# Spread entry weights, moving values for the sample, and a tail whose first three gate/up blocks are scaled afterwards

## The edit

The entry norm's weights are loaded as one row of 4 KB in place of a broadcast to 128 partitions; TensorE spreads the row with a column of ones, and ScalarE copies it out ahead of its first square. In the sample's stage the turned probabilities are the still operand and all 512 columns of values move; the sums of all heads are scaled by the inverse of the softmax's total, turned, and each head's own block is copied out, behind the latent heads' products; the scaling of the probabilities goes. In the tail the first three gate/up blocks take `x2` made from rows that have the gain but not the scale of the pre-norm, a column's scale being multiplied into their sums; the others take scaled rows, kept in `oT`. The square sums (folded on GpSimd, multiplied between two gate/up blocks) are made beside these blocks. The closing chunk of a projection finishes its output blocks one after the other, three chunks are split early in place of two, the order of the splits shifts, and both residual halves are added by VectorE.

```diff
+        gain_row, ones_row = a_st[0][0:1, 0:D], sums[2][0:1, 0, :]
+        ones_there, gain_made, gain_there = [k.sem(f"entry_{n}") for n in ("ones_there", "gain_made", "gain_there")]
...
+                sp.dma_start(gain_row, entry_pre.unsqueeze(0)).then_inc(entry_gain_in, 16)
...
-                        sp.dma_start(entry_gain, entry_pre.partition_broadcast(P)).then_inc(entry_gain_in, 16)
...
+                act.wait_ge(gain_made, 1)
+                for h in range(2):
+                    act.activation(entry_gain[:, h * HALF:h * HALF + HALF], bank[:, 2 * h, :], ACT.Copy).then_inc(gain_there, 1)
...
-                        dve.wait_ge(entry_gain_in, 16)
+                        dve.wait_ge(gain_there, 2)
...
+                dve.memset(ones_row, 1.0).then_inc(ones_there, 1)
...
+                pe.wait_ge(entry_gain_in, 16)
+                pe.wait_ge(ones_there, 1)
+                for h in range(2):
+                    last = pe.matmul(bank[:, 2 * h, :], ones_row, gain_row[:, h * HALF:h * HALF + HALF], start=True, stop=True)
+                last.then_inc(gain_made, 1)
...
+        fox_out = bank[:, 1, 0:PAIRS * P].rearrange("p (j n) -> p j n", j=PAIRS)
+        def own_head(e):
+            return [fox_out[e * VD:e * VD + VD, j, (2 * j + e) * SR:(2 * j + e + 1) * SR] for j in range(PAIRS)]
...
-                pe.wait_ge(scaled, 1)
+                pe.wait_ge(exped, 2)
                 p_turn(1)
...
                 pe.wait_ge(p_taken, 2)
-                for j in range(PAIRS):
-                    dst, both = bank[:, 3, j * 2 * SR:(j + 1) * 2 * SR], slice(j * 2 * SR, (j + 1) * 2 * SR)
-                    for r in range(CK):
-                        pe.matmul(dst, fv[:, r, j * P:j * P + P], pT[1][:, r, both], start=r == 0, stop=False)
-                    last = pe.matmul(dst, s["v_rows"][sample, PT, j * P:j * P + P], pTn[1][:, both], start=False, stop=True)
-                last.then_inc(fox_made, 1)
+                for r in range(CK):
+                    pe.matmul(bank[:, 3, :], pT[1][:, r, :], fv[:, r, :], start=r == 0, stop=False)
+                pe.matmul(bank[:, 3, :], pTn[1][:, :], s["v_rows"][sample, PT, :], start=False, stop=True).then_inc(fox_made, 1)
                 pe.wait_ge(latT_taken, 1)
...
                 last.then_inc(mla_made, 1)
+                pe.wait_ge(fox_taken, 1)
+                for j in range(PAIRS):
+                    last = pe.transpose(bank[:, 1, j * P:j * P + P], p_rows[0][:, j * P:j * P + P], ident)
+                last.then_inc(fox_turned, 1)
...
                 act.wait_ge(fox_made, 1)
-                fox = bank[:, 3, 0:PAIRS * 2 * SR].rearrange("p (j n) -> p j n", j=PAIRS)
+                act.wait_ge(inverted, 2)
+                act.activation(p_rows[0][:, 0:FW], bank[:, 3, :], ACT.Copy, scale=inverse[:, 1:2]).then_inc(fox_taken, 1)
+                act.wait_ge(mla_made, 1)
+                copy(oT[:, 0:PAIRS, P:P + SR], bank[:, 6, 0:PAIRS * SR].rearrange("p (j n) -> p j n", j=PAIRS)).then_inc(out_hi, 1)
+                act.wait_ge(fox_turned, 1)
                 for e in range(2):
                     rows = slice(e * VD, e * VD + VD)
-                    copy(oT[rows, PAIRS:2 * PAIRS, P:P + SR], fox[rows, :, e * SR:e * SR + SR]).then_inc(out_hi, 1)
-                act.wait_ge(mla_made, 1)
-                copy(oT[:, 0:PAIRS, P:P + SR], bank[:, 6, 0:PAIRS * SR].rearrange("p (j n) -> p j n", j=PAIRS)).then_inc(out_hi, 1)
+                    for j, src in enumerate(own_head(e)):
+                        last = copy(oT[rows, PAIRS + j, P:P + SR], src)
+                    last.then_inc(out_hi, 1)
...
-                dve.tensor_scalar(p_rows[1][:, :], p_rows[1][:, :], inverse[:, 1:2], None, ALU.mult).then_inc(scaled, 1)
...
-                fox = bank[:, 3, 0:PAIRS * 2 * SR].rearrange("p (j n) -> p j n", j=PAIRS)
                 low = slice(OWN_COLS + P, M2)
+                dve.wait_ge(out_hi, 1)
+                dve.tensor_tensor(oT[:, 0:PAIRS, low], bank[:, 6, 0:PAIRS * SR].rearrange("p (j n) -> p j n", j=PAIRS), plain(oT[:, 0:PAIRS, P:P + SR]), ALU.subtract)
                 for e in range(2):
                     rows = slice(e * VD, e * VD + VD)
-                    dve.wait_ge(out_hi, e + 1)
-                    dve.tensor_tensor(oT[rows, PAIRS:2 * PAIRS, low], fox[rows, :, e * SR:e * SR + SR], plain(oT[rows, PAIRS:2 * PAIRS, P:P + SR]), ALU.subtract)
-                dve.wait_ge(out_hi, 3)
-                dve.tensor_tensor(oT[:, 0:PAIRS, low], bank[:, 6, 0:PAIRS * SR].rearrange("p (j n) -> p j n", j=PAIRS), plain(oT[:, 0:PAIRS, P:P + SR]), ALU.subtract).then_inc(out_lo, 1)
+                    dve.wait_ge(out_hi, 2 + e)
+                    for j, src in enumerate(own_head(e)):
+                        last = dve.tensor_tensor(oT[rows, PAIRS + j, low], src, plain(oT[rows, PAIRS + j, P:P + SR]), ALU.subtract)
+                last.then_inc(out_lo, 1)
...
-EARLY = 2
+EARLY = 3
...
+PRE_BANK = 7
+PRE_SUMS_AT = 3
+UNSCALED = 3
+LEAD_UNTIL = 8
+FOLDED = ((slice(0, 2), slice(2, 4)), (slice(4, 6), slice(6, 8)))
...
-        mix_norm, pre_norm, end_norm = [ColumnNorm(k, n, squares, s["ones"], bank[:, 0, 0:OWN_COLS], f) for n, f in (("mix", 1.0), ("pre", 1.0), ("end", 0.5))]
+        mix_norm, pre_norm, end_norm = [ColumnNorm(k, n, squares, s["ones"], bank[:, b, 0:OWN_COLS], f) for n, b, f in (("mix", 0, 1.0), ("pre", PRE_BANK, 1.0), ("end", 0, 0.5))]
...
                 def rows_of_weights(c, moving, total, first, finish):
-                    for i in range(CHUNK_ROWS):
+                    closing = first + CHUNK_ROWS == total
+                    for i, n in [(i, n) for n in range(KD) for i in range(CHUNK_ROWS)] if closing else [(i, n) for i in range(CHUNK_ROWS) for n in range(KD)]:
                         m = first + i
-                        for n in range(KD):
-                            at = slice(i * D + n * P, i * D + n * P + P)
-                            last = product(bank[:, n, :], w_hi[c % SPLIT_RING][:, at], w_lo[c % SPLIT_RING][:, at], moving[:, m, :], m == 0, m == total - 1)
-                            if m == total - 1:
-                                last.then_inc(finish, 1)
+                        at = slice(i * D + n * P, i * D + n * P + P)
+                        last = product(bank[:, n, :], w_hi[c % SPLIT_RING][:, at], w_lo[c % SPLIT_RING][:, at], moving[:, m, :], m == 0, m == total - 1)
+                        if m == total - 1:
+                            last.then_inc(finish, 1)
                     return last
...
+                def gate_up_part(c, g, u, some):
+                    for kk in some:
+                        if c == GU_AT and g == 0:
+                            pe.wait_ge(x_lo, kk + 1)
+                        if c == GU_AT + UNSCALED and g == 0 and kk % KH == 0:
+                            pe.wait_ge(xn_lo, kk // KH + 1)
+                        at = slice((2 * kk + g) * P, (2 * kk + g + 1) * P)
+                        last = product(bank[:, u % TAIL_BANKS, :], w_hi[c % SPLIT_RING][:, at], w_lo[c % SPLIT_RING][:, at], (x2 if c < GU_AT + UNSCALED else oT)[:, kk, :], kk == 0, kk == KD - 1)
+                        if kk == KD - 1:
+                            last.then_inc(made, 1)
+                def pre_sums():
+                    pe.wait_ge(pooled, len(FOLDED))
+                    for n in (0, 1, KH, KH + 1):
+                        last = pe.matmul(pre_norm.total, s["ones"], squares[:, n, :], start=n == 0, stop=n == KH + 1)
+                    last.then_inc(pre_norm.summed, 1)
...
                 pe.wait_ge(resT_ok, 1)
                 mix_norm.sums(pe)
-                pe.wait_ge(resT_ok, 2)
-                keep_clock(pe, bank[:, 1, 0:M2], oT[:, 0, 0:P], oT[:, 0, :], 38)
-                pre_norm.sums(pe, tuple(range(KH, KD)) + tuple(range(KH)))
-                keep_clock(pe, bank[:, 1, 0:M2], oT[:, 0, 0:P], oT[:, 0, :], 32)
-                for f in range(FC):
+                pe.wait_ge(resT_ok, KD)
+                keep_clock(pe, bank[:, 1, 0:M2], oT[:, 0, 0:P], oT[:, 0, :], 22)
...
+                for some in (range(KH), range(KH, KD)):
+                    for g in range(2):
+                        gate_up_part(GU_AT, g, g, some)
...
+                        if u == PRE_SUMS_AT:
+                            pre_sums()
+                        if u == PRE_BANK:
+                            pe.wait_ge(pre_norm.root_ok, 1)
                         if u >= TAIL_BANKS:
...
+                        gate_up_part(c, g, u, range(KD))
...
                 pe.wait_ge(downT_ok, 2)
-                keep_clock(pe, bank[:, 1, 0:M2], oT[:, 0, 0:P], oT[:, 0, :], 30)
...
-                for c in range(1, OUT_CHUNKS + EARLY):
+                for c in range(1, OUT_CHUNKS + EARLY - 1):
                     split_high(c)
                 act.activation(mix_norm.root[:, 0:1], ident[:, 0:1], ACT.Sqrt)
+                split_high(OUT_CHUNKS + EARLY - 1)
                 for n in range(KD):
```

(148 more changed lines are left out.)

3 lines of the change are left out of this document (1 added, 2 removed).

## The program it belongs to

```python
def _rmsnorm(x, g):
    y = x32 * lax.rsqrt(jnp.mean(x32 * x32, axis=-1, keepdims=True) + EPS)
    return y * g

def _swiglu(x, w_gu, w_down):
    gate, up = jnp.split(x @ w_gu, 2, axis=-1)
    return (jax.nn.silu(gate) * up) @ w_down

# one layer; D_MODEL 1024, D_FF 2816, 1024 prompt rows, 8 streams of 16 rows with 512 cached
h = x + 0.5 * _rmsnorm(_swiglu(_rmsnorm(x, g1_pre), w1_gu, w1_down), g1_post)
mix, rows = _token_mix(_rmsnorm(h, gm_pre), ...)      # latent heads (mla), forgetting heads (fox)
h = h + _rmsnorm(mix, gm_post)
y = h + 0.5 * _rmsnorm(_swiglu(_rmsnorm(h, g2_pre), w2_gu, w2_down), g2_post)

# in _token_mix, the forgetting heads: softmax of scores with the decay, times the values
p = jax.nn.softmax(s, axis=-1)
o_fox = jnp.einsum('bhqk,bkhd->bqhd', p, v)
o = jnp.concatenate([o_mla, o_fox], axis=-1) @ w_out
```

## Where the time went without the edit

| what | value |
|---|---|
| time, median of 3 runs | 1280.01 us (1261.91 to 1326.62) |
| the profiled execution's own time | 1254.26 us |
| its span on the slowest core (core 6) | 1252.5 us |
| spans of the eight cores | 1234.6 to 1252.5 us |
| TensorE busy | 1203.5 us (96%) |
| VectorE, ScalarE, GpSimd busy | 801.7, 556.2, 486.4 us (64%, 44%, 39%) |
| DMA | 179.02 MB, mean 143 GB/s |

### Its profile

The page is one execution under the profiler, slowest core; times in us unless marked ns, Lnnn a source line. Parts: engine busy times, 40 slices in busy tenths (PEclk is TensorE's granted clock), DMA queues, the critical chain, the costliest instruction groups (busy, mean ns, idle before and its releaser), DMA issues. The chain is left out here.

```text
span 1252.5 us, 20735 instructions; the slowest of 8 cores (1234.6 to 1252.5 us)
## 1 busy us (share of the span) xinstructions
PE 1203.5 (96%) x7870; PEld 1122.5 (90%) x7870; DVE 801.7 (64%) x1388; ACT 556.2 (44%) x1069; POOL 486.4 (39%) x332
## 2 busy tenths in 40 slices
PE   3799999999999999999999999999988998999998
PEld 3699999999999999988888888899977876999998
DVE  5886666666666666554556897443857756476673
ACT  6732223232222323233434675434557775455553
POOL 2163535344443534244447751000005122447772
PEclk8799888888888888899999989999989999799999
DMA  7235354444436343587766773040220023589980
GB/s 228 68 123 165 119 181 141 133 155 141 151 115 196 125 136 119 154 239 206 220 198 172 233 230 102 19 126 19 57 80 1 12 87 136 135 212 230 257 279 19
DMA packets 170628, 179.02 MB, mean 143 GB/s; under 512 B 22258, under 2 KB 119874, under 8 KB 170274
## 3 DMA queue, kind: packets, MB, share of 16 engines
q1 hardware_dynamic: 170530, 177.70, 47.2%
HBM read 141.53 MB, written 36.13 MB: 142 GB/s over the span
## 5 line engine op out<-in xcount | busy, mean ns | idle before, releaser
L74 PE MATMUL ffn_bank<-x_hi,ffn_w_w_hi 128*128 128x256 f32 (+1 forms) x1232 | 367.9, 299 | 7.1 <-DVE x_lo L870 7.0
L75 PE MATMUL ffn_bank<-x_lo,ffn_w_w_hi 128*128 128x256 f32 (+1 forms) x1232 | 368.1, 299 | 0.0
L76 PE MATMUL ffn_bank<-x_hi,ffn_w_w_lo 128*128 128x256 f32 (+1 forms) x1232 | 367.3, 298 | 0.0
L74 PEld LDWEIGHTS ffn_bank<-x_hi,ffn_w_w_hi 128*128 128x128 f32 x1232 | 258.5, 210 | 8.3 <-DVE x_lo L870 8.2
L75 PEld LDWEIGHTS ffn_bank<-x_lo,ffn_w_w_hi 128*128 128x128 f32 x1232 | 258.4, 210 | 0.0
L76 PEld LDWEIGHTS ffn_bank<-x_hi,ffn_w_w_lo 128*128 128x128 f32 x1232 | 258.1, 209 | 0.0
L618 POOL TENSOR_TENSOR ffn_w_w_lo<-gu_raw,ffn_w_w_hi 128x512 fp32r<-128x512 f32 x88 | 120.6, 1371 | 146.7 <-ACT ffn_w_w_hi L653 146.7
L639 POOL TENSOR_TENSOR ffn_split_dn_lo<-ffn_in_dn_raw,ffn_split_dn_hi 128x512 fp32r<-128x512 f32 x88 | 126.1, 1437 | 130.9 <-ACT ffn_split_dn_hi L707 130.6
L618 POOL TENSOR_TENSOR ffn_w_w_lo<-ffn_w_s,ffn_w_w_hi 128x512 fp32r<-128x512 f32 x66 | 95.0, 1453 | 144.2 <-ACT ffn_w_w_hi L653 144.2
L74 PE MATMUL ffn_bank<-ffn_split_dn_hi,ffn_split_a_hi 128*128 128x512 f32 x308 | 125.5, 407 | 0.0
L76 PE MATMUL ffn_bank<-ffn_split_dn_hi,ffn_split_a_lo 128*128 128x512 f32 x308 | 125.0, 406 | 0.0
(11 more groups left out here) (468 smaller groups left out, 2623.1 us busy)
## 6 DMA issues: line engine op xcount, KB each, us to landing
gu_raw<-in_w_ffn_gu SPq DMA_DIRECT2D x44, 512.0 KB, 5.7
raw_a_raw<-in_w_ffn_gu SPq DMA_DIRECT2D x28, 512.0 KB, 8.9
ffn_w_w_raw<-in_w_ffn_down SPq DMA_DIRECT2D x11, 1024.0 KB, 5.3
a_rows<-ffn_w_a_st SPq DMA_DIRECT2D x22, 512.0 KB, 2.9
t_rows<-ffn_w_w_raw SPq DMA_DIRECT2D x44, 256.0 KB, 2.7
s_rows<-ffn_w_a_st SPq DMA_DIRECT2D x44, 256.0 KB, 2.8
ffn_in_dn_raw<-in_w_ffn_down SPq DMA_DIRECT2D x44, 256.0 KB, 3.8
ffn_in_dn_raw<-t_rows SPq DMA_DIRECT2D x44, 256.0 KB, 3.9
```

The costliest lines, as they stand in the source:

```text
L74: pe.matmul(out, w_hi, x_hi, start=first, stop=False)
L75: pe.matmul(out, w_hi, x_lo, start=False, stop=False)
L76: return pe.matmul(out, w_lo, x_hi, start=False, stop=last)
```

## Measured

Run time went down by 0.7%.

The changed kernel takes 1250.06 us (median of 5 runs, 1246.85 to 1254.99); the kernel before took 1261.91 us in 5 runs on the same chip. The ratio is 0.993, interval 0.9907 to 0.9953: 0.7% faster, about 8.8 us.

A forecast was written before the change was run, and what follows sets the result against it. Bound by TensorE, 96% busy, with a serial chain counting where the change acts. Terms -8 + 1 - 1.5 - 1 - 1.5 = -11 us take 1280 to 1269; with the profiled 1254, likeliest 1262 us, range 1235 to 1288.

The forecast's parts named there:

- Gap ahead of gate/up: Tail: first gate/up block needs only half the residual, unscaled gain and a split; start about 1101 us, not 1109.0: -8 us.
- Work moved beside gate/up: Gate/up: the square sums' norm runs beside three blocks; its extra VectorE and ScalarE work costs about 1 us.
- The weight stream as the limit: Gate/up: DMA 0.9 busy, weights can't start earlier; with 4 us of small sample operations, 1285 us; no separate chance.
- Sample: Value products: some 9 us become 5 to 10; small operations behind the latent heads add about 2.5; net 1 us less.
- Entry: Kernel start: first normalised row's 2.81 us wait for broadcast weights half recovered, also through 0.5 MB not loaded: -1.5 us.
- End: Kernel end: new order of the closing products and the last residual on VectorE give about 1.5 us.

## Review

### Why the prediction held in direction and size, and which of its terms did not

The forecast was 11 us less, within 2%; measured was a ratio of 0.993 (0.9907 to 0.9953), about 8.8 us less. The time itself, put at 1262 us, came out at 1250.06, inside a range of 53 us (1235 to 1288) that is six times as wide as the change and so tests little. The nearness of 11 and 8.8 is in part luck: gate/up gave back 2.9 us more than forecast, and the sample's stage gained 1.8 us more. The main cause of the gain is the first gate/up product no longer waiting for the pre-norm: between the output projection's last product and the first gate/up product lie 6.69 us in place of 14.84 (medians of the cores), and gate/up gives back 3.9 of these 8.15 us. The sample's stage adds -2.8, the entry -1.35, the end -0.9 us.

- **Gap ahead of gate/up, forecast -8:** measured -8.15. Scale, half of the add and one piece of a split were the right chain to count; with only the tail changed the gap was 6.75 us, with only entry and sample changed 14.98.
- **Work moved beside gate/up, forecast +1:** this is the term that was mis-sized, measured +3.9. The forecast gave the extra work of VectorE and ScalarE a price without saying what would wait for it. A block is the products of one chunk of weights (chunk 7 feeds block 7), which ScalarE first splits into a high part and VectorE and GpSimd into a low part, each engine in a fixed order. Of the 3.9 us, 0.5 go to a block fed in pieces, 1.0 to the square sums' own products, 1.6 to the wait for scaled rows ahead of block 3 (the first that needs them), and the rest to waits for the low parts of chunks 7 and 13 or, on two cores, to one block at a granted clock of 0.5. The wait ahead of block 3 is not the last word: with a fourth unscaled block it went away and gate/up took 94.4 us, since chunk 7's low part was not there and a granted clock of 0.5 followed. Putting ScalarE's copies of the scaled rows ahead of a weight split and the splits one block sooner brought gate/up to 89.9 us; the copies alone gave 92.5 and the splits alone 90.7. So the order is shown as a cause within gate/up; in the total it is not, as the kernel with both orders came to 0.9946 (0.9902 to 0.9991) of the one before. The order is hardly the only cause: the VectorE piece that block 3 waits for took 2.48 us and its twin 0.75, with GpSimd at work beside it, and the 1.7 us between them are more than the wait of 1.4 to 1.5. No run took this hindrance away by itself.
- **The weight stream as the limit (the forecast's way to the other side):** not what ended the waits in gate/up. The DMA share there rose from 0.89 to 0.96 on core 3, but TensorE waited for VectorE's parts of the weights, and ScalarE for VectorE's sums. It does show at the edges: on two cores of the changed kernel the gap ahead of gate/up was 7.2 and 7.6 us in place of 6.7, with ScalarE waiting 2.1 us for a load ahead of its squares; with the splits one block sooner one core took 11.7 us there, with TensorE waiting 3.1 us for the squares behind such a load, and another lost 4 us near the end of gate/up, where ScalarE waited for loads.
- **Sample, forecast -1:** measured -2.8 (and -3.2 on another chip, with entry and sample changed alone). The forecast let the lower clock fall on the new products as on the old ones, "5 to 10 us"; they took 4.68 us on every core, at a granted clock of 1.0; over the whole stage it was 0.92 in place of 0.72 on core 3. With entry and sample changed alone, three cores of eight entered these products at a granted clock of 0.5 and took 5.8 to 6.0 us. That the denser stream keeps the clock is argued from these rows; no run isolates it. The weight loads of this stretch fall from 7.71 to 3.25 us busy there. The Trainium skill, TensorE: Matmul & The Clock Gate, section LDWEIGHTS (loading the stationary operand), has a load's time go by its 128 columns whatever the rows; the trace before agrees, with 0.28 to 0.33 us for a load of 16 rows and 0.29 to 0.33 for one of 128 at the lower clock. The four turns, eight copies and eight differences cost 2.0 us (1069.98 to 1071.96 on core 0), not 2.5, as the copies and differences overlap and take 0.1 us each.
- **Entry, forecast -1.5:** measured -1.35, but not by the step that was named. The first row was to be scaled sooner; it is scaled at 8.95 us in place of 8.57 (medians), because the spreading products run for 3.78 us and ScalarE's copies stand ahead of its first square. Their four records stand 0.85 to 1.0 us apart, those of as many columns in the sample's stage 0.43; a lower clock is the likely reason, but the profile prints a granted clock of 1.00 for that window, so it is not shown. The gain comes with the second row (10.38 in place of 12.36): half a megabyte less is loaded ahead of it. That reason is argued from the traces; the load was not put back alone.
- **End, forecast -1.5 with the closing chunk's order:** -0.9 at the end, nothing at the output projection (17.56 us before and 18.13 after; on another chip 18.32 with the tail changed alone and 18.27 with the tail left as it was).

### What to carry to other kernels

When a norm is taken off a path and put beside the products, write down each engine's order over the next blocks and look for the first operand that then comes late; an engine that is idle on average has no room where its fixed order puts the late piece behind other work, or where another engine holds it up. Removing one wait can be worth nothing, or less, while a second stands close behind it, so test both together. Where the spread between cores exceeds the effect, compare stages within the traces.

### What the hardware showed

- Gaps of TensorE of 1.4 to 1.8 us were followed, on some cores and not on others, by a granted clock of 0.5: after the 1.4 to 1.5 us ahead of block 3 two cores of eight ran a block in 5.5 us in place of 3.95; with ScalarE's copies of the scaled rows moved ahead of a weight split, after 1.6 to 1.8 us ahead of block 7, six ran it in 5.6 us and one in 7.1.
- VectorE's elementwise operations with two operands in SBUF stretched while GpSimd worked: a 128x144 product took 1.80 us beside a GpSimd operation of 1.86 and 0.31 without one; the 128x1280 low part 3.12 us in place of 1.48. VectorE's busy time in gate/up grew by 22.8 us on core 3 (108 to 127 records), and 13.8 us of that are the 22 products of gate and up sums, which took 7.6 us before and 21.4 after. The Trainium skill, SBUF — State Buffer, section Who interferes with whom, says that such an operation takes its second input through a read interface that it shares with GpSimd, and that the shared ports are an exclusive lock; the 1.80 us, which end 0.16 us behind GpSimd's operation, agree.
